# Own rows of a hybrid attention layer: plain float32 matmuls in two halves of the array in place of split weights, and weight transfers in pairs

## The chip, the cores and the metric

The kernel runs on the 8 NeuronCores of one Trainium2 chip, as one program without any exchange between the cores. Its time is the device time of the slowest core, in microseconds (us). TensorE is PE in the profile (PEld is its weight load), VectorE is DVE, ScalarE is ACT, GpSimd is POOL, SyncE is SP.

## The reference

One layer of a streaming encoder for two request groups (256 prompt tokens, 64 sample tokens), all float32, model width D = 2048:

```
xn = RMSNorm(x);  p = xn @ w_in                     # one wide input projection, split into
                                                    # mq mk mv mo mi mf | aq ak av iq ik iw | cq | gates
A: mLSTM with matrix memory (8 heads of 128)        # mq, mk, mv, mo, mi, mf
B: indexer picks top-k keys per query, then softmax attention on them (aq, ak, av, iq, ik, iw)
C: cross-attention to 256 memory tokens             # cq, and RMSNorm(mem) @ w_mem_kv
h = x + (sum_b sigmoid(gate_b) * (branch_b @ w_branch[b])) @ w_out
u = RMSNorm(h) @ w_up (2 x 5632 wide);  causal conv of width 3;  y = silu(gate) * value
out = RMSNorm(h + y @ w_down)
```

Keys, values, states and caches of all tokens are returned too. The answer needs float32 quality, so no operand may be rounded once and left so.

## The kernel before

**Rows.** A core owns R = 44 rows: 32 prompt and 8 sample tokens, and two earlier rows of each group for the convolution. `down` has RF = R - HALO = 42 of them. Everything that depends only on a core's own tokens (`own` jobs: `cq iq aq mq mo g br0..2 out up down`) is computed for these rows. Keys, values and the memory's projections are computed by every core for all tokens (`mem_k`, `mem_v`, `ctx` jobs `ak av mk mv`).

**Units.** All weights stream from HBM once per core, in NU = 588 units of 128 x 1024 floats (512 KB; the eight of `ak` have 688 columns). A job is one output block of 512 columns, and a unit of an own job holds two k tiles of it. 512 of the 588 units are own, 76 are not. `job_list` writes the order of the units by hand; the wide jobs are spread among own jobs by `mixed`. The order of the stages is: `mem_k` (units 0 to 15), `mem_v` among `cq`, `iq` (to 55), `ak`, `av`, `mk`, `mv` among `aq`, `g`, `mq`, `mo`, `br2` and part of `br1` (56 to 267), the rest of `br1`, then `br0`, `out`, `up`, `down` with own units alone (268 to 587).

**Buffers.** Units land in slots that `places()` hands out in advance: NR = 10 slots `w_raw` all the time, NX = 10 more (`w_raw_more`) after unit 263, when the x buffers are free, and NA = 4 (`w_raw_late`) after the last `out` unit. SP issues a unit's transfer when the slot's last unit was used by PE (`w_used`). Beside an `up` job SP also waits for a transpose of the job before the last (`s.turned`) before it sends two rows of state.

**Split.** A float32 product is made of float32r products, one pass each. ACT casts a unit to float32r (`w_hi`, line 907), DVE subtracts to get the rest (`w_lo`, line 1161, in the slot of the raw unit), both LEAD = 4 units ahead of PE. For own rows the stationary operand is [rows hi | rows lo], 2 x 44 = 88 columns, and the unit's weights are the moving operand: per k tile one matmul with `w_hi` and one with `w_lo`, each 512 columns into 88 rows of a bank (`own_unit`). For the wide jobs the kernel makes the three products hi x hi, lo x hi, hi x lo (`token_unit`, `feature_unit`).

**After a job.** ACT moves the bank to SBUF (`evict`, tile `out_tokens`), PE transposes and adds the two halves at once by four plain float32 matmuls with a doubled identity (`turn`: 88 x 128 stationary, 44 columns moving), and ACT or DVE takes the result out of bank TB (`take`). Each result that feeds a later own job is split again into hi and lo (`merge`, `gated`, `lo_part` and others).

**Order.** `schedule()` attaches steps to units (`AFTER`), and every engine runs, for each unit t, the unit's own work and then the steps of t. PE's line 559 is every matmul (`mm`), line 562 every transpose (`turn_`).

Of the kernel before, what the change touches and what calls it, by code (L numbers as in the profile page):

```python
# [15 lines left out]
F32R = mybir.dt.float32r  # L16
# [5 lines left out]
P = 128  # L22
# [19 lines left out]
H2 = 2 * R  # L42
KEYS = TP + PAST + TS
# [25 lines left out]
INPUTS = ("br0", "br1", "br2")  # L69

# [84 lines left out]

def places():
# [9 lines left out]
    slot, before, times = {}, {}, {}  # L166
    for u in range(NU):

        n = min((n for n in range(len(held)) if u <= until[n]), key=lambda n: -1 if held[n] is None else held[n])
# [5 lines left out]
SLOT, BEFORE, TIMES = places()  # L175
STATE_AT = {j.first + 3: j for j in JOBS if j.name == "up"}
FLOATS = {u: j.tiles * j.cols for j in JOBS for u in j.units}


def schedule():  # L180
# [23 lines left out]
    for j in JOBS:  # L204
        if j.kind == "own":
# [78 lines left out]
class Signals:  # L284


    def __init__(self, sem):
# [6 lines left out]
        self.states_in, self.conv_in, self.rows_in, self.x_gained, self.x_hi, self.x_st = (  # L294
            sem("states_in"), sem("conv_in"), sem("rows_in"), sem("x_gained"), sem("x_hi"), sem("x_st"))
# [4 lines left out]
        self.evicted, self.roped, self.turned, self.t_read, self.mem_k_out, self.ctx_out = (  # L300
            sem("evicted"), sem("roped"), sem("turned"), sem("t_read"), sem("mem_k_out"), sem("ctx_out"))
        self.c_scored, self.c_max, self.c_exp, self.c_inv, self.c_turned, self.c_pT, self.c_rows, self.c_backed = (
            sem("c_scored"), sem("c_max"), sem("c_exp"), sem("c_inv"), sem("c_turned"), sem("c_pT"), sem("c_rows"), sem("c_backed"))
        self.c_valued, self.c_hi, self.c_lo, self.if_turned, self.gates, self.rows = (
            sem("c_valued"), sem("c_hi"), sem("c_lo"), sem("if_turned"), sem("gates"), sem("rows"))
# [6 lines left out]
        self.q_prob, self.q_turned, self.q_pT, self.q_valued, self.q_hi, self.q_lo = (  # L312
            sem("q_prob"), sem("q_turned"), sem("q_pT"), sem("q_valued"), sem("q_hi"), sem("q_lo"))
# [6 lines left out]
        self.a_nums, self.a_gated, self.a_hi, self.a_lo, self.kw = (  # L320
            sem("a_nums"), sem("a_gated"), sem("a_hi"), sem("a_lo"), sem("kw"))
        self.state_psum, self.p_state, self.s_state, self.m_acc, self.m_hi, self.m_lo = (
            sem("state_psum"), sem("p_state"), sem("s_state"), sem("m_acc"), sem("m_hi"), sem("m_lo"))
        self.h_gain, self.h_hi, self.h_lo, self.h_square, self.conv_out = (
            sem("h_gain"), sem("h_hi"), sem("h_lo"), sem("h_square"), sem("conv_out"))
        self.u_in, self.gate_tanh, self.y_new, self.y_hi, self.y_lo = (
            sem("u_in"), sem("gate_tanh"), sem("y_new"), sem("y_hi"), sem("y_lo"))
# [7 lines left out]
def layer(nc, a, o):  # L335
    with ExitStack() as ctx:
# [47 lines left out]
        gth, ybuf = r("ffn_tanh", [4, RF]), r("y", [2, 4, RF])  # L384
        ccols, ustate, IIup = r("conv_cols", [4, 8 * FB]), r("u_last", [8 * FB, 2, 2]), r("combine_up", [R])
        hT, hg, x2st = r("h", [KT, R]), r("h_gained", [4, R]), r("h_parts", [KT, H2], F32R)
# [4 lines left out]
        xg, xcsq = r("x_own_gained", [KT, R]), r("x_square_sum", [3 * P])  # L391
# [3 lines left out]
        yst = r("y_parts", [FF // P, 2 * RF], F32R)  # L395
# [14 lines left out]
        hn, hnt = r("h_heads", [MH, R]), r("h_tokens", [MH // 2, P])  # L410
# [6 lines left out]
        mst = r("merged_parts", [KT, H2], F32R)  # L417
# [7 lines left out]
        xo, xst = r("x_own", [KT, R]), r("x_own_parts", [KT, H2], F32R)  # L425
# [10 lines left out]
        bst = [r(f"branch_parts{b}", [8, H2], F32R) for b in range(3)]  # L436
        over = Region(at, at + 2 * 8 * H2 * 4)
# [76 lines left out]
        def _(sp):  # L514
            sp.dma_start(gcols[:, :, :].rearrange("p g k -> p (g k)"), a["gain_cols"]).then_inc(s.gains_in, 16)
            for j in range(NU):
# [4 lines left out]
                if BEFORE[j] is not None:  # L521
                    sp.wait_ge(s.w_used, BEFORE[j] + 1)
# [1311 lines left out]
```

## Time and profile before

| | |
|---|---|
| median of 3 runs | 1044.86 us (1043.51 to 1093.01) |
| the profiled execution | 1047.3 us |
| its span on the slowest core (core 5) | 1045.5 us |
| spans of the cores | 1039.4 to 1045.5 us |
| bytes moved by a core | 321.65 MB, 308 GB/s over the span |
| PE, DVE, ACT busy | 913.5, 855.2, 741.4 us |

The profile is one execution. All its times are us from the first instruction. Matmuls are pipelined, so the length that is shown for one (0.39 us) is longer than the distance between the starts of two that follow each other; it is the distance that counts.

### The profile page before, as it was taken

What the parts mean: (1) busy time and instruction counts of PE and PEld (TensorE: products, weight loads), DVE (VectorE), ACT (ScalarE), POOL (GpSimd) and SP (SyncE); (2) the same over time, 40 slices, a digit from 0 to 9 for tenths busy, and PEclk for the clock granted to TensorE, in tenths of its full rate; (3) what the DMA queues carried; (4) which work ended last, traced back from release to release, by engine and by line L of the source; (5) the groups of instructions that cost most, each with busy time, mean ns of one, the idle gap of its engine ahead of it and who ended that gap; (6) DMA issues with size and microseconds to landing.
All of it is one profiled execution on the core that took longest, in us unless ns stands there. A gap on an engine that the chain in (4) does not pass through costs nothing.

```text
span 1045.5 us, 12687 instructions; the slowest of 8 cores (1039.4 to 1045.5 us)
## 1 busy us (share of the span) xinstructions
PE 913.5 (87%) x4371; PEld 634.5 (61%) x4371; DVE 855.2 (82%) x1107; ACT 741.4 (71%) x976; POOL 52.1 (5%) x80
## 2 busy tenths in 40 slices
PE   4989989999989999999998968877778777778776
PEld 4977758877757777777765745444444444434443
DVE  4969877689997878687799879888888888887776
ACT  5557686877666676665777768887787877766674
POOL 0200014330000000020000000000000000000000
PEclk9999999999999999999999988888888989999999
DMA  8999899987988999997999999999999999999993
GB/s 261 318 333 320 263 293 296 318 280 251 325 292 272 281 306 313 303 296 260 330 328 330 330 322 333 332 336 327 333 327 331 332 324 329 328 331 335 324 345 117
DMA packets 88951, 321.65 MB, mean 308 GB/s; under 512 B 10388, under 2 KB 10592, under 8 KB 88376
## 3 DMA queue, kind: packets, MB, share of 16 engines
q1 hardware_dynamic: 86488, 312.69, 91.7%
q0 software_dynamic: 2400, 8.16, 2.5%
q8 instruction: 35, 0.57, 0.2%
q14 instruction: 28, 0.23, 0.1%
HBM read 316.39 MB, written 4.42 MB: 307 GB/s over the span
## 4 chain that ended last, share of the span: by engine, by line
PE 48%; DMA 27%; DVE 15%; ACT 5%; issue 4%; SPq 0%; ACTq 0%; DVEq 0%
PE bank L559 47%; DMA w_raw<-in_w 26%; DVE w_lo L1161 9%; ACT w_hi L907 3%; DMA w_raw_more<-in_w 1%; ACT conv L1012 1%; PE bank L562 1%; DVE conv L1322 1%; DVE score L1416 1%; DVE conv L1316 1%; DMA mem_raw<-in_memT 1%; DVE top L1414 1%; DVE w_lo_late L1161 1%; DVE score L1404 0%; DVE w_lo_more L1161 0%
## 5 line engine op out<-in xcount | busy, mean ns | idle before, releaser
L1161 DVE TENSOR_TENSOR w_lo<-w_raw,w_hi 128x1024 fp32r<-128x1024 f32 (+1 forms) x449 | 535.6, 1226 | 116.4 <-ACT w_hi L907 113.3
L907 ACT CAST w_hi<-w_raw 128x1024 fp32r<-128x1024 f32 (+1 forms) x449 | 456.3, 1042 | 149.1 <-DMA w_raw<-in_w 88.3
L559 PE MATMUL bank<-w_hi,h_parts 128*88 128x512 f32 x352 | 158.6, 450 | 59.0 <-DVE w_lo L1161 27.4
L559 PE MATMUL bank<-w_hi,x_own_parts 128*88 128x512 f32 x336 | 136.1, 405 | 7.7 <-DVE w_lo L1161 7.4
L559 PE MATMUL bank<-w_lo,x_own_parts 128*88 128x512 f32 x336 | 132.2, 393 | 0.0
L559 PEld LDWEIGHTS bank<-w_hi,h_parts 128*88 128x88 f32 x352 | 60.0, 170 | 117.7 <-DVE w_lo L1161 43.9
L1161 DVE TENSOR_TENSOR w_lo_more<-w_raw_more,w_hi 128x1024 fp32r<-128x1024 f32 x83 | 99.1, 1220 | 17.0 <-ACT w_hi L907 16.3
L907 ACT CAST w_hi<-w_raw_more 128x1024 fp32r<-128x1024 f32 x83 | 85.7, 1047 | 23.8 <-DMA w_raw_more<-in_w 21.8
L559 PE MATMUL bank<-w_hi,y_parts 128*84 128x512 f32 x176 | 76.7, 436 | 25.2 <-DVE w_lo L1161 13.5
L559 PE MATMUL bank<-w_lo,h_parts 128*88 128x512 f32 x180 | 78.9, 439 | 0.0
L1161 DVE TENSOR_TENSOR w_lo_late<-w_raw_late,w_hi 128x1024 fp32r<-128x1024 f32 x56 | 66.9, 1221 | 13.1 <-ACT w_hi L907 12.9
L559 PEld LDWEIGHTS bank<-w_hi,x_own_parts 128*88 128x88 f32 x336 | 51.9, 154 | 37.3 <-DVE w_lo L1161 15.5
L559 PE MATMUL bank<-w_hi,x_hi 128*128 128x512 f32 (+2 forms) x192 | 71.7, 373 | 3.0 <-DVE w_lo L1161 2.7
L907 ACT CAST w_hi<-w_raw_late 128x1024 fp32r<-128x1024 f32 x56 | 57.9, 1046 | 18.8 <-DMA w_raw_late<-in_w 15.3
L559 PE MATMUL bank<-w_hi,x_lo 128*128 128x512 f32 (+2 forms) x192 | 69.9, 364 | 0.0
L559 PE MATMUL bank<-w_lo,x_hi 128*128 128x512 f32 (+2 forms) x192 | 69.7, 363 | 0.0
L559 PEld LDWEIGHTS bank<-w_hi,y_parts 128*84 128x84 f32 x176 | 27.7, 157 | 65.2 <-DVE w_lo L1161 30.0
L559 PEld LDWEIGHTS bank<-w_lo,x_own_parts 128*88 128x88 f32 x336 | 52.0, 155 | 20.2
L559 PE MATMUL bank<-mem_hi,w_hi 128*128 128x256 f32 x128 | 37.4, 292 | 13.1 <-DVE w_lo L1161 13.1
L559 PE MATMUL bank<-w_lo,y_parts 128*84 128x512 f32 x110 | 45.6, 415 | 0.0
L559 PEld LDWEIGHTS bank<-w_hi,x_hi 128*128 128x128 f32 x192 | 36.6, 190 | 12.9 <-DVE w_lo L1161 5.7
L559 PEld LDWEIGHTS bank<-consts,out_tokens 88*128 88x128 f32 x296 | 39.4, 195 | 7.7 <-ACT out_tokens L956 3.8
(334 smaller groups left out, 1429.1 us busy)
## 6 DMA issues: line engine op xcount, KB each, us to landing
w_raw<-in_w SPq DMA_DIRECT2D x441, 512.0 KB, 9.8
w_raw_more<-in_w SPq DMA_DIRECT2D x83, 512.0 KB, 15.8
w_raw_late<-in_w SPq DMA_DIRECT2D x56, 512.0 KB, 16.5
w_raw<-in_w SPq DMA_DIRECT2D x8, 344.0 KB, 8.4
mem_raw<-in_memT SPq DMA_DIRECT2D x4, 512.0 KB, 11.0
x_raw<-in_xT SPq DMA_DIRECT2D x2, 1024.0 KB, 12.7
mem_kT<-in_cache_mem_kT POOLq DMA_DIRECT2D x1, 1024.0 KB, 13.8
cache_mem_v<-in_cache_mem_v POOLq DMA_DIRECT2D x1, 1024.0 KB, 18.1
```

What stands on the lines that cost most here:

```text
L559: return pe.matmul(out, lhsT, rhs, start=first, stop=last)
L562: return pe.transpose(out, in_, ident[0:in_.shape[0], 0:in_.shape[0]])
L907: act.copy(whi[:, u % NH, 0:FLOATS[u]], raw_of(u)).then_inc(s.w_hi, 1)
L1012: act.activation(cb[:, j.i % 2, f, :], in_[:, f, HALO:R], ACT.Identity, bias=ccols[:, 3, k:k + 1], scale=ccols[:, 2, k:k + 1])
L1161: dve.tensor_tensor(lo_of(u), raw_of(u), f32(whi[:, u % NH, 0:FLOATS[u]]), ALU.subtract).then_inc(s.w_lo, 1)
L1316: own_.did(dve.scalar_tensor_tensor(c[:, f, :], u[:, f, 1:R - 1], ccols[:, 1, k0 + f:k0 + f + 1], c[:, f, :], ALU.mult, ALU.add))
L1322: last = dve.scalar_tensor_tensor(c[:, f, :], u[:, f, 0:R - 2], ccols[:, 0, k0 + f:k0 + f + 1], c[:, f, :], ALU.mult, ALU.add)
L1414: own_.did(dve.max(top8[0:H2, :], score[0:H2, :]))
L1416: own_.did(dve.match_replace(score[0:H2, :], top8[0:H2, :], score[0:H2, :], TAKEN))
```

## The change

Own rows are no longer split. Their stationary operand is plain float32 of 44 (`down`: 42) columns; even k tiles are multiplied in the left half of the array (output rows from 0), odd ones in the right half (output rows from ODD = 64), with the raw unit as the moving operand. An own unit is then two float32 matmuls of 512 columns. The halves of a bank, now rows 0 to 43 and 64 to 107, are added later. ACT's cast and DVE's subtraction run for the 76 wide units alone; PE waits for the transfer's own semaphore (`raw_in`) in an own unit. All later splits of own results (`own_parts`, `merge`, `gated`, `a_gate`, the low parts of `c_back` and `q_values`) go; scale factors move into `evict`.

For the 33 own jobs in ADDED (all but `out`, `up`, `down`) `turn` is four real transposes of 108 x 128, and a new DVE step `add` sums the halves from TB into `out_tokens`; `take` reads there, one unit later. `out`, `up` and `down` keep the matmul with the doubled identity.

Weights from unit 16 on come two units to a transfer of 1 MB (282 pairs, `w_pairs`, 8 KB in a row per partition, into two neighbouring slots); the eight units of `ak` and the first 16 stay single. A pair is sent when both of its slots are free. The ring of ten slots so looks 9 units ahead in place of 10 until unit 263.

```diff
...
+PAIRS = unit_pairs(16)
+ALONE = [u for u in range(NU) if u not in PAIRS and u - 1 not in PAIRS]
...
+    pairs = ([(n, n + 1) for n in range(0, NR, 2)] + [(NR, NR + 1), (NR + 3, NR + 4), (NR + 5, NR + 6), (NR + 7, NR + 8)]
+             + [(n, n + 1) for n in range(NR + NX, NR + NX + NA, 2)])
...
+            p = min((p for p in pairs if u + 1 <= min(until[n] for n in p)), key=lambda p: max(-1 if held[n] is None else held[n] for n in p))
+            before[u] = max(held[n] for n in p)
...
-            put(j.last + late + 0, ("take", j))
-            if j.name in ("br0", "out"):
-                put(j.last + late + 2, ("merge", j))
+            if j.name in ADDED:
+                put(j.last + late, ("add", j))
+            put(j.last + late + (j.name in ADDED), ("take", j))
...
+                elif j in PAIRS:
+
+                    n = SLOT[j]
+                    t, n = (raw, n) if n < NR else (raw_x, n - NR) if n < NR + NX else (raw_a, n - NR - NX)
+                    sp.dma_start(t[:, n:n + 2, :], a["w_pairs"][PAIRS.index(j)]).then_inc(raw_in[SLOT[j]], 16)
...
-                m = 2 * RF if j.name == "down" else H2
-                out = G[j.banks[0]][0:m, :]
-                for k in range(2):
-                    kt_ = 2 * n + k
-                    if kt_ % 4 == 0 and j.i == 0 and j.name in ("out", "up", "down"):
-                        pe.wait_ge(s.m_lo if j.name == "out" else s.h_lo if j.name == "up" else s.y_lo, kt_ // 4 + 1)
-                    c = slice(k * NC, k * NC + NC)
-                    mm(out, st[:, kt_, 0:m], whi[:, u % NH, c], kt_ == 0, False)
-                    last = mm(out, st[:, kt_, 0:m], lo_of(u)[:, c], False, kt_ == j.nk - 1)
+                m = RF if j.name == "down" else R
+                if n % 2 == 0 and j.i == 0 and j.name in ("out", "up", "down"):
+                    pe.wait_ge(s.merged if j.name == "out" else s.h_gain if j.name == "up" else s.y_new, n // 2 + 1)
+                pe.wait_ge(raw_in[LANDS[u]], 16 * TIMES[u])
+                for k, at in enumerate((0, ODD)):
+                    last = mm(G[j.banks[0]][at:at + m, :], st[:, 2 * n + k, 0:m], raw_of(u)[:, k * NC:k * NC + NC],
+                              n == 0, 2 * n + 2 == j.nk)
...
-                    last = mm(TB[:, f * w:f * w + w], gs[0:m, j.n % 2, f * P:f * P + P], both)
+                    x = gs[0:m, j.n % 2, f * P:f * P + P]
+                    last = turn_(TB[:, f * P:f * P + m], x) if j.name in ADDED else mm(TB[:, f * w:f * w + w], x, both)
...
-                act.wait_ge(raw_in[SLOT[u]], 16 * TIMES[u])
-                if u >= NH:
-                    act.wait_ge(s.w_used, u - NH + 1)
-                act.copy(whi[:, u % NH, 0:FLOATS[u]], raw_of(u)).then_inc(s.w_hi, 1)
+                if u not in SPLIT_NO:
+                    return
+                n = SPLIT_NO[u]
+                act.wait_ge(raw_in[LANDS[u]], 16 * TIMES[u])
+                if n >= NH:
+                    act.wait_ge(s.w_used, SPLIT_UNIT[n - NH] + 1)
+                act.copy(whi[:, n % NH, 0:FLOATS[u]], raw_of(u)).then_inc(s.w_hi, 1)
...
-                dve.tensor_tensor(lo_of(u), raw_of(u), f32(whi[:, u % NH, 0:FLOATS[u]]), ALU.subtract).then_inc(s.w_lo, 1)
-
-            def lo_part(out, x, hi, done):
-                dve.tensor_tensor(out, x, f32(hi), ALU.subtract).then_inc(done, 1)
+                if u not in SPLIT_NO:
+                    return
+                n = SPLIT_NO[u]
+                dve.wait_ge(s.w_hi, n + 1)
+                dve.tensor_tensor(lo_of(u), raw_of(u), f32(whi[:, n % NH, 0:FLOATS[u]]), ALU.subtract).then_inc(s.w_lo, 1)
...
+            def add(j):
+
+                dve.wait_ge(s.turned, j.n + 1)
+                halves = TB[:, :].rearrange("p (f e t) -> p f t e", f=4, e=2)
+                dve.tensor_reduce(own_turned(j), halves[:, :, 0:R, :], AX.X, ALU.add).then_inc(s.added, 1)
...
```

PE among the units of `ak` (an own unit, the transposes of an own job, a sum for the norm, then a unit of `ak`). `x_own_parts` are the own rows as hi and lo, `x_own_gained` the same rows unsplit, `x_square_sum` a sum for the norm, `x_hi`, `x_lo` the tokens of all. Before:

```order
L559 MATMUL bank<-w_hi,x_own_parts 88x512
L559 MATMUL bank<-w_lo,x_own_parts 88x512
L559 MATMUL bank<-consts,out_tokens 128x44 x4
L559 MATMUL bank<-consts,x_square_sum 128x1 x3
L559 MATMUL bank<-w_hi,x_hi 128x344
L559 MATMUL bank<-w_hi,x_lo 128x344
```

And now:

```order
L601 MATMUL bank<-w_lo,x_sample_parts 128x344
L601 MATMUL bank<-w_raw,x_own_gained 44x512 x4
L604 MATMUL bank<-consts,out_tokens 128x108 x4
L601 MATMUL bank<-consts,x_square_sum 128x1 x3
L601 MATMUL bank<-w_hi,x_hi 128x344
L601 MATMUL bank<-w_hi,x_lo 128x344
```

The order of the steps is the same; each own matmul now writes 44 rows of one half, and what stands before and after it uses the whole width of the array. In PE's order of the changed kernel there are 107 such stretches of whole-width work among the own units ahead of `out`: 60 hold a wide unit, 47 only transposes or other small steps.

DVE where the indexer picks its keys (`MAX`, `MATCH_REPLACE` on `score`), between units of `g` and `mk`. Before:

```order
L1404 SCALAR_TENSOR_TENSOR score<-relu,index_weights,score 88x576 x2
L1409 TENSOR_TENSOR score<-score,admissible 88x576
L1161 TENSOR_TENSOR w_lo<-w_raw,w_hi 128x1024 x2
L1414 MAX top_147<-score 88x8
L1416 MATCH_REPLACE score<-top_147,score 88x576
L1161 TENSOR_TENSOR w_lo<-w_raw,w_hi 128x1024 x3
```

And now:

```order
L1415 SCALAR_TENSOR_TENSOR score<-relu,index_weights,score 88x576 x4
L1420 TENSOR_TENSOR score<-score,admissible 88x576
L1191 TENSOR_TENSOR w_lo<-w_raw,w_hi 128x1024
L1292 TENSOR_REDUCE out_tokens<-bank 128x176
L1425 MAX top_144<-score 88x8
L1427 MATCH_REPLACE score<-top_144,score 88x576
```

Most subtractions are gone from between the steps, and the new sum of the halves (line 1292) stands among them.

## Rows read from the trace of the kernel before

**Rows 1.** The page: slowest core, granted clock and traffic in 40 slices.
```profile
span 1045.5 us, 12687 instructions; the slowest of 8 cores (1039.4 to 1045.5 us)
...
PEclk9999999999999999999999988888888989999999
...
GB/s 261 318 333 320 263 293 296 318 280 251 325 292 272 281 306 313 303 296 260 330 328 330 330 322 333 332 336 327 333 327 331 332 324 329 328 331 335 324 345 117
```

**Rows 2.** Busy time by stretch, core 5; then clock, DMA share, GB/s.
```profile
0.00:132.00 132.00, 115.57 (x703) 97.87 (x704) 101.56 (x130) 81.27 (x102) 6.59 (x15) 0.99 0.95 300
132.00:522.00 390.00, 381.34 (x1935) 286.43 (x1933) 309.33 (x340) 270.57 (x364) 42.72 (x60) 1.00 0.92 294
522.00:1028.00 506.00, 407.17 (x1694) 245.05 (x1694) 434.20 (x624) 383.54 (x506) 2.76 (x5) 0.93 1.00 330
```

**Rows 3.** DMA issues: count, KB of each, us from issue to landing.
```profile
w_raw<-in_w SPq DMA_DIRECT2D x441, 512.0 KB, 9.8
...
w_raw_late<-in_w SPq DMA_DIRECT2D x56, 512.0 KB, 16.5
```

**Rows 4.** The chain that ended last, 250 to 360 us: start, length, what.
```profile
250.74 3.50 DVE w_lo L1161 x3
...
310.62 20.52 PE bank L559 x94
331.52 23.51 PE bank L559 x114
```

**Rows 5.** What PE's weight loads waited for, 56 to 522 us: total, times, longest.
```profile
PEld bank L559 <- DVE w_lo L1161: 22.3, 29, 2.4
PEld bank L559 <- issue: 11.9, 34, 0.6
```

**Rows 6.** Matmuls in order of time from 301.3 us: start, length (PE).
```profile
301.40 0.39 PE L559 MATMUL bank<-w_lo,x_own_parts 128*88 128x512 f32 x1
301.63 1.16 PE L559 MATMUL bank<-akT,a_qT 128*88 128x512 f32 x4
302.60 0.45 PE L559 MATMUL bank<-w_hi,x_own_parts 128*88 128x512 f32 x1
```

**Rows 7.** Matmuls from 138.8 us, around scores in two array halves (PE).
```profile
138.85 0.39 PE L559 MATMUL bank<-w_hi,x_own_parts 128*88 128x512 f32 x1
139.08 0.40 PE L559 MATMUL bank<-w_lo,x_own_parts 128*88 128x512 f32 x1
139.41 1.08 PE L559 MATMUL bank<-mem_kT,c_qT 128*64 128x256 f32 x8
140.42 0.46 PE L559 MATMUL bank<-w_hi,x_own_parts 128*88 128x512 f32 x1
140.72 0.39 PE L559 MATMUL bank<-w_lo,x_own_parts 128*88 128x512 f32 x1
```

**Rows 8.** Matmuls from 197 us: the turn of an own job (PE).
```profile
197.34 0.39 PE L559 MATMUL bank<-w_lo,x_own_parts 128*88 128x512 f32 x1
197.57 0.98 PE L559 MATMUL bank<-consts,out_tokens 88*128 88x44 f32 x8
198.38 0.44 PE L559 MATMUL bank<-w_hi,x_own_parts 128*88 128x512 f32 x1
```

**Rows 9.** Matmuls from 530.7 us: four transposes of 108 rows (PE).
```profile
530.75 0.59 PE L562 MATMUL bank<-consts,h_tokens 108*128 108x108 f32 x4 [0.62 <-DVE h_tokens L1509]
531.11 0.46 PE L559 MATMUL bank<-w_hi,branch_parts 128*88 128x512 f32 x1
```

**Rows 10.** The chain that ended last, from 1015 us on.
```profile
1015.52 17.39 DMA w_raw<-in_w
...
1032.94 1.06 ACT w_hi L907
...
1034.02 1.24 DVE w_lo L1161
...
1035.31 1.17 PE bank L559 x4
```

More of the change, by code:

```diff
@@ L42 @@
 H2 = 2 * R
+ODD = 64
+HB, HF = ODD + R, ODD + RF
 KEYS = TP + PAST + TS
@@ L153, with unit_pairs @@
 OWN = [j for j in JOBS if j.kind == "own"]
+FLOATS = {u: j.tiles * j.cols for j in JOBS for u in j.units}
+def unit_pairs(u):
+    starts = []
+    while u < NU - 1:
+        if FLOATS[u] == FLOATS[u + 1] == UC:
+            starts.append(u)
+            u += 1
+        u += 1
+    return starts
+PAIRS = unit_pairs(16)
+ALONE = [u for u in range(NU) if u not in PAIRS and u - 1 not in PAIRS]
 def places():
@@ L166, in places @@
     slot, before, times = {}, {}, {}
+    pairs = ([(n, n + 1) for n in range(0, NR, 2)] + [(NR, NR + 1), (NR + 3, NR + 4), (NR + 5, NR + 6), (NR + 7, NR + 8)]
+             + [(n, n + 1) for n in range(NR + NX, NR + NX + NA, 2)])
     for u in range(NU):
+        if u - 1 in PAIRS:
+            continue
+        if u in PAIRS:
+            p = min((p for p in pairs if u + 1 <= min(until[n] for n in p)), key=lambda p: max(-1 if held[n] is None else held[n] for n in p))
+            before[u] = max(held[n] for n in p)
+            count[p[0]] += 1
+            for e in range(2):
+                slot[u + e], times[u + e], held[p[e]] = p[e], count[p[0]], u + e
+            continue
         n = min((n for n in range(len(held)) if u <= until[n]), key=lambda n: -1 if held[n] is None else held[n])
@@ L175 @@
 SLOT, BEFORE, TIMES = places()
+LANDS = {u: SLOT[u - 1 if u - 1 in PAIRS else u] for u in range(NU)}
 STATE_AT = {j.first + 3: j for j in JOBS if j.name == "up"}
-FLOATS = {u: j.tiles * j.cols for j in JOBS for u in j.units}
 def schedule():
@@ L470, in layer, with own_turned @@
         heads = lambda ap, n: ap.rearrange("p (h c) -> p h c", h=n)
-        ROWS = [H2 if j.name != "down" else 2 * RF for j in OWN]
+        ROWS = [HB if j.name != "down" else HF for j in OWN]
+        SCALE = {"br0": 0.25, "br1": 0.5, "br2": 0.5, "out": 1.0, "down": 0.5}
+        SPLIT_NO = {u: n for n, u in enumerate(u for j in JOBS if j.kind != "own" for u in j.units)}
+        SPLIT_UNIT = {n: u for u, n in SPLIT_NO.items()}
+        ADD_NO = {j.n: n for n, j in enumerate(j for j in OWN if j.name in ADDED)}
+        def own_turned(j):
+            return heads(gs[:, j.n % 2, 0:4 * R] if j.name in ADDED else TB[:, 0:4 * R], 4)
         INPUT = {"br0": 0, "br1": 1, "br2": 2}
@@ L640, in sums @@
                     pe.wait_ge(s.own_squares, 1)
-                    last = mm(M[0][0:H2, 0:1], sqd[:, :], one)
+                    last = mm(M[0][0:HB, 0:1], sqd[:, :], one)
                 elif i == 2:
@@ L651, in sums @@
                     pe.wait_ge(s.h_square, 1)
-                    last = mm(M[0][0:H2, 0:1], sqd[:, :], one)
+                    last = mm(M[0][0:HB, 0:1], sqd[:, :], one)
                 last.then_inc(s.summed, 1)
@@ L671, in turn @@
                     pe.wait_ge(s.consts_in, 16)
-                m, w, both = (2 * RF, RF, II42[0:2 * RF, :]) if j.name == "down" else (H2, R, II)
+                m, w, both = (HF, RF, II42[0:HF, :]) if j.name == "down" else (HB, R, II)
                 if j.name == "up":
@@ L1275, in take @@
                     if b == 0:
-                        dve.sem_inc(s.m_acc, 1)
+                        dve.wait_ge(s.kw, 1)
+                        dve.tensor_tensor(mst[:, four, :], sum_, part[:, :, :], ALU.add).then_inc(s.merged, 1)
                 elif j.name == "out":
@@ L1776, in lay_out @@
 def lay_out(x):
+    weights = weight_units(x)
     tokens = np.concatenate([x["x_prompt"][0], x["x_sample"][0]])
```

223 lines of the change are left out of this document (91 added, 132 removed).

## The prediction, made before the changed kernel ran

> **What bounds the kernel now.** I read the page's slices first, then the stretches, then the chain and PE's own waits. The slices of traffic [rows 1] show two regimes: from the first slice to about the twentieth the rate moves between 251 and 333 GB/s, and from then on it stays at 322 to 345 until the last. The stretches give sums [rows 2]: from 522 to 1028 us the DMA engines are busy all the time (share 1.00) at 330 GB/s, while PE, DVE and ACT have room. Transfers there are issued 16.5 us before they land, in the first ring 9.8 us [rows 3], so they queue behind each other. That half is bound by bytes, and the change moves the same bytes. Before 522 us the DMA is not full (294 GB/s from 132 us on). There the reader is to see PE: the chain that ended last [rows 4] runs through PE without a break for 20.5 and 23.5 us from 310 us on, and only around 250 us, where the indexer's steps share DVE, through DVE's subtractions. PE's weight loads waited 22.3 us for `w_lo` in all of 56 to 522 us [rows 5]. So of the 466 us, PE had nothing to do for want of split weights in at most 22.
>
> The DVE and ACT columns tempt to another reading. Over 500 units no longer need 1.24 us of DVE and 1.06 us of ACT each [rows 10], more than 600 us of DVE work. But that work lies beside PE in the first half and beside the DMA in the second. What its removal is worth is the 22 us of waits, and the last unit's own split.
>
> **The change part by part.** All sums are made against the profiled execution, 1047.3 us with a span of 1045.5 us; the median of the runs is 2.4 us lower, and I take the change in us over to it.
>
> Own units. Before, four float32r matmuls that follow each other by 0.23 us [rows 7] are 0.92 us. A plain float32 matmul of 512 columns and one of 64 took 0.97 us together [rows 6], so one of 512 takes 0.86. Two of them in two halves take 0.86 if the halves run side by side and 1.72 if not. The trace has this geometry: the scores of branch C are four plain matmuls of 256 columns, alternately in rows 0 to 63 and 64 to 97, with different moving data, and the next matmul starts 1.01 us after the first [rows 7]. One after another they would need four times 0.43 us, 1.72. So the halves do overlap, and I take 0.86. 216 own units stand ahead of `out`: 216 x 0.06 = 13 us less PE.
>
> Crossing between half-width and whole-width work. The same rows show what a change of width costs. The last matmul before the scores starts at 139.08, so the scores could start at 139.31, and start at 139.41: 0.10. They should take 0.86 and take 1.01: 0.15. The matmul after them is followed after 0.30 in place of 0.23: 0.07. Together 0.32 us for one way there and back. Now each of the 107 whole-width stretches among own units ahead of `out` makes this crossing; 60 with a wide unit paid nothing before, since there own matmuls had 88 columns, and 47 small ones I count as paying the last 0.07 already: 60 x 0.32 + 47 x 0.25 = 31 us more PE. It's the dearest unknown of this sum. Its bounds are 0 us (the next unit's weights load ahead and hide it) and about 0.6 us for one, twice the row, if both halves must run dry each time: 0 to 60 us. I take the row, since it is the same pair of shapes beside the same neighbours.
>
> What these rows show agrees with the Trainium skill, TensorEngine Tiling (Array Packing), Key Properties: a change of tiling mode, not of the tile alone, drains TensorE. By its speedup table alone (twofold for a small dimension of 64) nothing would be charged for the crossings, and the sum would come out 31 us lower.
>
> Turns. The four matmuls with the doubled identity took 0.81 us (197.57 to 198.38) [rows 8]; four transposes of 108 rows took 0.36 (530.75 to 531.11) [rows 9], and those of the change have that shape. 33 x 0.45 = 15 us less PE. `out`, `up` and `down` keep their form, and lie in the half where PE has room.
>
> The new `add` on DVE: 33 reductions of 128 x 352. The trace lacks it. A subtraction of 1024 columns is 1.24 us, so one is under that and over nothing, at most 41 us of DVE in all, in stretches where DVE gives back far more. It stands between turn and take, and PE's next turn waits for that take. Jobs are eight units apart, `br` jobs four, 3.4 us; it's hidden. If DVE were still as full as around 250 us, it wouldn't be. ACT's evict of a bank gets a wait for the take of two jobs before, which is as old; ACT has given up 1.06 us per own unit, and nothing else stands behind it.
>
> Waits. Of the 22 us for `w_lo`, part was the DMA's. PE gets an own unit 2.3 us (one cast and one subtraction) sooner after landing, and its wide units' splits no longer queue. But the ring looks 9 units ahead in place of 10, and a unit lands with its neighbour, after 1 MB instead of 0.5. I take 12 of 22 as gone, bounds 22 gained and 5 lost. The 11.9 us for "issue" [rows 5] are PE's own and stay.
>
> Sum for PE ahead of `out`: -13 + 31 - 15 = +3. With the waits: -9.
>
> The second half. PE needs 0.86 us for a unit, the DMA 512 KB at 330 GB/s, 1.59 us. Casts, subtractions and `merge` steps leave, none of them late. No gain, and no loss while slots are enough: up to nine pairs are in hand against 19 single slots, and 16.5 us of queue [rows 3] are ten units. A pair makes one transfer of two; the bytes and the engines are the same. With the DMA share at 1.00 no idle time between transfers is left to close. I take 0 for it; the bounds are the highest and lowest full slices there, 345 and 322 GB/s [rows 1]: 506 x (1 - 330/345) = 22 us faster to 506 x (330/322 - 1) = 13 us slower.
>
> The end. Now a cast of 1.06, a subtraction of 1.24 and four matmuls stand behind the last landing [rows 10]. After it, both units of the last pair: 2.3 saved, 0.86 added, -1.5 us.
>
> All: -9 - 1.5 = -10.5 us. 1047.3 - 10.5 = 1036.8 for a profiled execution, and 1044.86 - 10.5 = 1034 as the median, 1.0% faster. A measurement of this kernel can tell about 2% (1024 and 1066) from no change.
>
> **The rivals.** First, the crossings cost nothing, since PE's queue loads the next weights ahead. For: a load of weights is hidden under the running matmul everywhere in the fp32r stream, where the distance is a bare 0.23 us [rows 7]. Against: the 0.15 us that the scores lose. Then PE needs 28 us less, all 22 of waits may go as well, and the DMA becomes the bound: up to 522 us it moved 132 x 300 + 390 x 294 GB/s us = 154 MB, at 330 that is 468 us and some 8 for the start, 476. So 30 to 46 us are gained there: 1044.86 - 38 - 1.5 = 1005.
>
> Second, the rate of the byte-bound half rises with transfers of 1 MB: at 345 GB/s, the best slice [rows 1], 22 us: 1034 - 22 = 1012. Against it stands that this slice was reached with 512 KB. The rule comes from the Trainium skill, DMA: Bandwidth & Descriptors, Rules for kernel authors: at least 1 MiB per DMA for maximum bandwidth; the trace only shows engines that are already busy all the time.
>
> Third, slower: the clock. TensorE's granted clock falls below full speed from slice 24 on, with a mean of 0.93 in the second half [rows 1, 2], where PE waits for bytes. Every dip there ended by itself. The change makes PE's work shorter and puts it in bursts of two units. At half clock an own unit takes 1.72 us, and a turn (0.86, an eighth for each unit) 0.2, so 1.9 against the DMA's 1.59. If the clock stayed at half through the 264 units of `up` and `down`, it would cost 264 x 0.33 = 87 us: 1121. It decides only where the mean clock falls below (0.86 + 0.1) / 1.59 = 0.61. For: nothing in the trace runs half-width float32 for long. Against: at half clock PE would be busy throughout, and in the first half, where it is, the clock is 0.99 to 1.00 [rows 2].
>
> Fourth, the halves don't overlap over 512 columns as they do over 256: an own unit 1.72 us, 216 x 0.8 = 173 us in the first half and 0.13 + 0.1 us per unit in the second, some 70: near 1290. Against: the scores.
>
> Fifth, crossings at twice the row: 31 us more than the forecast, 1065.
>
> **How the numbers follow.** The forecast (1034, with its own range of 1024 to 1045 from crossings of 0.2 to 0.4 us and waits of 5 to 20) has 0.50. Free crossings 0.18, a faster DMA 0.10, dear crossings 0.12, the clock 0.07, serial halves 0.03. Faster by over 2% are the second and third of these and a tail of the forecast: 0.32. Slower by over 2%: clock, halves and a little of the dear crossings, 0.12. Within 2%: 0.56. Left out of the range are the clock and serial halves (0.10) and the lower part of the free crossings and of a faster DMA (0.08): 1002 to 1060.
>
> **What would show it.** Own matmuls with starts in the two halves some 0.01 us apart, and 0.86 us from one unit to the next where units follow each other; 0.1 to 0.15 us lost at each side of a wide unit; the last unit ahead of `out` done some 9 us sooner than now; 330 GB/s and share 1.00 after it; DVE and ACT less than half as busy as now; the slowest core's span near 1035. The prediction is wrong if the second half's rate moves, if the clock stays low there, or if stretches ahead of 522 us shrink to the DMA's 476.

## The result, and the profile after

The changed kernel takes 1030.5 us (median of 4 runs, 1028.6 to 1031.6), the kernel before 1044.2 us in the same comparison: ratio 0.986, interval 0.984 to 0.988. It is 13.7 us faster where 10.5 were forecast (1034). (Now and then a run of any kernel is some per cent longer on one or both dies at a lower clock; medians and ratios here are taken without such runs.) The profiled execution took 1030.1 us, span 1028.3.

The page's slices, slowest core, to hold against [rows 1]:

```profile
span 1028.3 us, 10606 instructions; the slowest of 8 cores (1018.6 to 1028.3 us)
...
PEclk9999999899999999999999999999999999999998
...
GB/s 277 325 335 251 269 262 304 329 236 249 314 340 304 290 294 330 301 301 277 322 324 337 349 334 338 342 345 331 341 346 339 342 344 349 327 344 347 333 342 140
```

The stretches (busy PE, PEld, DVE, ACT, POOL; clock, DMA share, GB/s), beside [rows 2]:

```profile
0.00:132.00 132.00, 114.13 (x682) 85.53 (x683) 73.44 (x107) 55.66 (x76) 6.71 (x15) 0.97 0.93 291
132.00:522.00 390.00, 379.72 (x1881) 209.21 (x1881) 125.81 (x192) 111.53 (x196) 31.91 (x60) 0.99 0.92 297
522.00:1010.00 488.00, 351.08 (x1636) 112.16 (x1634) 68.12 (x293) 64.78 (x170) 2.80 (x5) 0.99 1.00 340
```

DVE's busy time from 522 to 1010 us went from 420 to 68 us, and in 132 to 522 us from 309 to 126, and the first two stretches move 291 and 297 GB/s where they moved 300 and 294. The gain stands in the third line: 340 GB/s for 330. The last ten full slices of [rows 1] have a mean of 331 GB/s (324 to 345), here of 341 (327 to 349), at a DMA share of 1.00 in both.

Matmuls in order of time from 299.7 us (start, length; PE), beside [rows 6 to 9]:

```profile
299.69 0.39 PE L601 MATMUL bank<-w_lo,x_sample_parts 128*128 128x512 f32 x1
300.01 1.06 PE L601 MATMUL bank<-w_raw,x_own_gained 128*44 128x512 f32 x4
301.00 0.59 PE L604 MATMUL bank<-consts,out_tokens 108*128 108x108 f32 x4
301.52 1.92 PE L601 MATMUL bank<-w_raw,x_own_gained 128*44 128x512 f32 x8
303.38 1.09 PE L601 MATMUL bank<-akT,a_qT 128*88 128x512 f32 x2
```

Two own units at 301.52 and the way back end at 303.38: 1.86 us for two, so 0.86 each plus 0.14. (In the trace the two matmuls of a unit start 0.007 us apart, one in each half.) The unit at 300.01 needs 0.99, the wide matmul ahead of it 0.32 where 0.23 is its distance elsewhere.

The first wide matmul behind own units pays too. Before, where own work and wide work had full width, and after, around three own units:

```profile
325.27 0.40 PE L559 MATMUL bank<-w_lo,x_own_parts 128*88 128x512 f32 x1
325.50 0.39 PE L559 MATMUL bank<-w_hi,x_hi 128*128 128x512 f32 x1
325.73 0.39 PE L559 MATMUL bank<-w_hi,x_lo 128*128 128x512 f32 x1
```
```profile
293.13 0.39 PE L601 MATMUL bank<-w_lo,x_sample_parts 128*128 128x512 f32 x1
293.44 2.78 PE L601 MATMUL bank<-w_raw,x_own_gained 128*44 128x512 f32 x12
296.15 0.50 PE L601 MATMUL bank<-w_hi,x_hi 128*128 128x512 f32 x1
296.49 0.39 PE L601 MATMUL bank<-w_hi,x_lo 128*128 128x512 f32 x1
```

Over all cores from 56 us on, the medians are 0.32 us for the last wide matmul ahead of own units (0.23 before), 0.13 us more in the own units, and 0.34 for the first wide one behind them (0.23 before). So one visit to half width between wide units costs 0.09 + 0.13 + 0.10 = 0.32 us. The turn takes 0.52 with its own step back to half width, before 0.81.

The page's group of the new `add`, and the issues (count, KB, us to landing), beside [rows 3]:

```profile
L1292 DVE TENSOR_REDUCE out_tokens<-bank 128x176 f32<-128x352 f32 x33 | 17.2, 521 | 84.5 <-PE bank L604 84.5
...
w_raw<-in_w_pairs SPq DMA_DIRECT2D x216, 1024.0 KB, 11.1
w_raw_more<-in_w_pairs SPq DMA_DIRECT2D x36, 1024.0 KB, 20.2
w_raw_late<-in_w_pairs SPq DMA_DIRECT2D x30, 1024.0 KB, 21.3
```

The chain that ended last, at the longest wait of PE in 132 to 522 us (start, length, what):

```profile
185.74 3.21 PE bank L601 x22
188.95 0.02 issue
188.97 10.83 DMA w_raw<-in_w_pairs
...
199.82 0.02 ACT w_hi L952
...
200.78 0.69 ACT out_tokens L1003
201.47 0.04 issue
201.51 1.94 PE bank L601 x4
```

It's a loop: PE frees two slots at 188.95, SP sends the pair, it lands 10.83 us later, ACT's cast of a wide unit waits for it, and the eviction that PE's next job needs stands behind that cast. The pair's way makes up most of its length; from the landing to the end of the eviction ACT takes 1.7 us. While the pair is under way the DMA engines are full, and a quarter of their time goes to transfers that GpSimd issued from 182 us on (queue q0, the caches of the indexer's branch):

```profile
187.00:200.00 13.00, 11.02 (x61) 7.42 (x59) 2.14 (x8) 1.70 (x5) 0.00 (x0) 1.00 1.01 319
...
q0 software_dynamic: 308, 0.90, 25.1%
```

And the end, beside [rows 10]:

```profile
996.54 20.70 DMA w_raw<-in_w_pairs
1017.25 0.04 issue
1017.29 1.94 PE bank L601 x8
1019.23 0.02 issue
1019.25 0.61 ACT out_tokens L999
```

PE starts on the last data 0.04 us after they land, no longer 2.3 us (cast and subtraction).

Where the 17.7 us between the two spans (mean of the eight cores, 1042.4 and 1024.7) arose, by the transfers' records: 154.4 MB have arrived at 520.4 us before and 519.9 after (0.5); from there to 300 MB it takes 441.0 and 427.3 us (13.7); to the last landing 67.7 and 65.8 (1.9); from it to the end 13.3 and 11.7 (1.6).

### The profile page after: what moved, and what is told of

Read it like the earlier page. It is cut to its first block, busy times and chain, and to the rows that moved or that the text cites. A ratio compares the mean times of both kernels' runs of the same rounds, so it can differ in the third digit from the quotient of the medians.

```text
span 1028.3 us, 10606 instructions; the slowest of 8 cores (1018.6 to 1028.3 us)
## 1 busy us (share of the span) xinstructions
PE 854.7 (83%) x4239; PEld 410.4 (40%) x4239; DVE 270.4 (26%) x601; ACT 232.8 (23%) x443; POOL 41.4 (4%) x80
## 4 chain that ended last, share of the span: by engine, by line
PE 51%; DMA 46%; DVE 1%; ACT 1%; issue 1%; SPq 0%; ACTq 0%; DVEq 0%
PE bank L601 48%; DMA w_raw<-in_w_pairs 31%; DMA w_raw_more<-in_w_pairs 6%; DMA w_raw_late<-in_w_pairs 6%; PE bank L604 2%; DMA w_raw<-in_w 2%; DMA mem_raw<-in_memT 1%; DVE w_lo L1191 0%; ACT w_hi L952 0%; SPq L568 0%; DVE h_tokens L1516 0%; ACT L956 0%; ACT out_tokens L999 0%; ACT mem_hi L956 0%; DVE y_gained L1357 0%
## 5 line engine op out<-in xcount | busy, mean ns | idle before, releaser
L601 PE MATMUL bank<-w_raw,x_own_gained 128*44 128x512 f32 x672 | 164.1, 607 | 4.3 <-ACT out_tokens L1003 3.5
L601 PE MATMUL bank<-w_raw,h_gained 128*44 128x512 f32 x400 | 96.8, 603 | 43.6 <-DMA w_raw<-in_w_pairs 41.0
L1191 DVE TENSOR_TENSOR w_lo<-w_raw,w_hi 128x1024 fp32r<-128x1024 f32 (+1 forms) x76 | 90.6, 1198 | 158.3 <-ACT w_hi L952 157.9
L952 ACT CAST w_hi<-w_raw 128x1024 fp32r<-128x1024 f32 (+1 forms) x76 | 76.7, 1014 | 117.1 <-DMA w_raw<-in_w_pairs 73.5
L601 PE MATMUL bank<-w_raw,y_product 128*42 128x512 f32 x208 | 49.9, 599 | 27.8 <-DMA w_raw<-in_w_pairs 27.8
L601 PEld LDWEIGHTS bank<-w_raw,h_gained 128*44 128x44 f32 x400 | 22.3, 120 | 108.1 <-DMA w_raw<-in_w_pairs 48.2
L601 PEld LDWEIGHTS bank<-w_raw,x_own_gained 128*44 128x44 f32 x672 | 35.6, 119 | 70.8 <-issue 61.2
L601 PE MATMUL bank<-w_raw_more,h_gained 128*44 128x512 f32 x160 | 38.4, 600 | 18.9 <-DMA w_raw_more<-in_w_pairs 18.9
L601 PE MATMUL bank<-w_raw,branch_rows 128*44 128x512 f32 x160 | 39.2, 601 | 3.6 <-DMA w_raw<-in_w_pairs 3.6
L601 PEld LDWEIGHTS bank<-w_lo,x_hi 128*128 128x128 f32 x192 | 36.2, 188 | 5.4
L601 PEld LDWEIGHTS bank<-w_hi,x_lo 128*128 128x128 f32 x192 | 36.2, 189 | 4.0
## 6 DMA issues: line engine op xcount, KB each, us to landing
w_raw<-in_w_pairs SPq DMA_DIRECT2D x216, 1024.0 KB, 11.1
x_raw<-in_xT SPq DMA_DIRECT2D x2, 1024.0 KB, 10.5
```

The lines of the kernel that those rows point to most:

```text
L601: return pe.matmul(out, lhsT, rhs, start=first, stop=last)
L952: act.copy(whi[:, n % NH, 0:FLOATS[u]], raw_of(u)).then_inc(s.w_hi, 1)
L1191: dve.tensor_tensor(lo_of(u), raw_of(u), f32(whi[:, n % NH, 0:FLOATS[u]]), ALU.subtract).then_inc(s.w_lo, 1)
```

## The experiments

Five chips took part, and the kernel before took 1044.2 us on the first and 1055 to 1057 on the others (medians). So a time counts by its ratio to the kernel before on the same chip, and stages are compared within a row of chips. The last two columns are means over the cores: the first product of the numerator on PE (`v_tokens,decays`, with which the first half's work ends), and the time from 154.4 to 300 MB arrived with its rate, 145.6 MB by that time.

| run | chip | us | ratio to before | first product of the numerator | 154.4 to 300 MB |
|---|---|---|---|---|---|
| before, after | 1 | 1044.2, 1030.5 | 0.986 (0.984 to 0.988) | 519.9, 518.1 | 441.0 (330), 427.3 (341) |
| e1_pairs_alone | 2 | 1051.9 | 0.997 (0.996 to 0.998) | 529.4 | 434.1 (335) |
| e2_single | 2 | 1044.3 | 0.990 (0.988 to 0.992) | 516.3 | 443.3 (328) |
| e3_split_kept | 2 | 1043.1 | 0.989 (0.987 to 0.991) | 522.0 | 434.4 (335) |
| e4_late_pairs | 2 | 1032.2 | 0.978 (0.977 to 0.980) | 513.5 | 432.8 (336) |
| c_before | 3 | 1059.5 | one run | 524.6 | 445.4 (327) |
| c_after | 3 | 1040.8 | 0.985 (0.982 to 0.987) | 522.4 | 433.8 (336) |
| e5_wide_twos | 3 | 1050.9 | 0.993 (0.991 to 0.996) | 525.0 | 433.3 (336) |
| e7_pairs_4k | 3 | 1053.9 | 0.997 (0.995 to 0.999) | 524.8 | 443.7 (328) |
| c_late_pairs | 4 | 1032.9 | 0.978 (0.977 to 0.980) | 516.1 | 433.7 (336) |
| e8_fours | 4 | 1029.8 | 0.975 (0.973 to 0.977) | 515.8 | 432.3 (337) |
| e9_steps_first | 4 | 1037.4 | 0.983 (0.981 to 0.984) | 520.0 | 433.0 (336) |
| e10_less_data | 5 | 1036.1 | 0.981 (0.979 to 0.983) | 518.3 | other bytes |

**What made the second half faster?** Either the form of the transfers, or that ACT and DVE no longer read and write SBUF for the splits. The first four kernels cross the two. e1, on the kernel before:

```diff
-                sp.dma_start(raw_of(j), a["w"][j][:, 0:FLOATS[j]]).then_inc(raw_in[SLOT[j]], 16)
+                elif j in PAIRS:
...
+                    sp.dma_start(t[:, n:n + 2, :], a["w_pairs"][PAIRS.index(j)]).then_inc(raw_in[SLOT[j]], 16)
```

> The kernel before with one part of the change alone: units sent two to a transfer of 1 MB (8 KB in a row per partition); weights of own units are still split by ACT and DVE, PE works as before. The changed kernel took 1030.5 us and the kernel before 1044.5; nearly all of the difference arose behind 522 us, where the transfers ran at 340 GB/s in place of 330 (167 MB, some 15 us). Theory T (the transfer's form: 8 KB pieces, half as many descriptors, sets the rate): 340 GB/s behind 522 us here too, so some 15 us off the second half, nothing off the first, 1030 to 1033. Rival S (the casts and subtractions of ACT and DVE, 6.2 times 512 KB of SBUF traffic per unit, had slowed the writes of the transfers into SBUF, and their removal is the gain): 330 GB/s, 1043 to 1047. In the first half I expect 0 to +3 us by either, from the ring that looks 9 units ahead in place of 10.

e2, on the changed kernel:

```diff
-PAIRS = unit_pairs(16)
+PAIRS = unit_pairs(NU)
```

> The changed kernel with every unit sent alone again (512 KB, 4 KB in a row per partition, ring of ten single slots); the rest of the change stays. Theory T (the form of the transfer sets the rate of the second half): 330 GB/s behind 522 us, the 15 us come back there, 1041 to 1046 less what the first half wins. Rival S (less SBUF traffic of ACT and DVE is the gain): 340 GB/s stay, 1028 to 1031. First half: if the waits of PE at 70 us (5.3 us) and 198 us (3.6 us) of the changed kernel come from the later landing of a 1 MB pair, they shrink, and the first half ends 3 to 8 us sooner than in the changed kernel; if they come from the order of steps on ACT and DVE alone, it ends within 1 us of it.

e3, on the changed kernel:

```diff
-        SPLIT_NO = {u: n for n, u in enumerate(u for j in JOBS if j.kind != "own" for u in j.units)}
+        SPLIT_NO = {u: n for n, u in enumerate([u for j in JOBS if j.kind != "own" for u in j.units] + list(range(268, NU)))}
...
+                if u in SPLIT_NO:
+                    pe.wait_ge(s.w_lo, SPLIT_NO[u] + 1)
```

> The changed kernel, with pairs, in which ACT still casts and DVE still subtracts for every own unit from 268 on (the result goes to w_hi and nobody reads it; PE multiplies the raw unit but waits for DVE's step, so that the slot isn't refilled under it). This puts the SBUF traffic of the splits back beside the paired transfers. Theory T: 340 GB/s stay behind 522 us, 1030 to 1032 (ACT and DVE need less than 1.4 us a unit, and a unit lands every 1.55 us). Rival S: the rate falls towards 330 GB/s, 1040 to 1045. A share for each would lie between.

e4, on the changed kernel:

```diff
-PAIRS = unit_pairs(16)
+PAIRS = unit_pairs(264)
```

> The changed kernel with units alone up to unit 263 and pairs from 264 on, so each half has the form that theory T and the ring favour. Second half as in the changed kernel by either theory (340 GB/s). First half: if pairs cost the waits at 70 and 198 us, it ends 3 to 8 us sooner and the time is 1023 to 1028; if pairs had instead helped the rate there too (T applied to the first half, where 291 and 297 GB/s are moved at a DMA share of 0.92 to 0.93), it ends up to 4 us later, 1031 to 1035; within 1 us if neither.

The stretch from 522 to 1010 us of e1, e2, e3 and e4, the slowest core of each (columns as above):

```profile
522.00:1010.00 488.00, 394.43 (x1656) 238.93 (x1655) 417.54 (x610) 365.22 (x495) 2.76 (x5) 0.93 1.00 334
```
```profile
522.00:1010.00 488.00, 365.68 (x1574) 93.96 (x1570) 68.10 (x293) 64.79 (x170) 2.80 (x5) 0.99 1.00 328
```
```profile
522.00:1010.00 488.00, 375.74 (x1628) 114.19 (x1626) 417.07 (x600) 363.30 (x479) 2.80 (x5) 0.94 1.00 334
```
```profile
522.00:1010.00 488.00, 345.85 (x1579) 108.78 (x1579) 65.35 (x279) 64.19 (x169) 2.80 (x5) 0.99 1.00 337
```

e2 has almost no splits and runs at 328; e3 has all of them and runs at 334. On this chip pairs are worth 10.5 us of that stretch (e2 against e4, 443.3 to 432.8), the splits' traffic 1.6 (e3 against e4). Theory T holds, S is left with about an eighth. What T said of whole times failed for e1: 3 us faster, not 12 or more, though its second half is as fast as e3's. Ahead of 522 us it loses: its numerator starts at 529.4 us, that of c_before on another chip at 524.6, where 0 to 3 us later was expected.

In e4, and in e2, the first half is quicker than with pairs: PE's waits between 56 us and the numerator are 11.1 and 13.1 us, in e3, with pairs there, 19.2; the changed kernel had 15.6 on its chip. (Mean of the cores. A wait is what lies between two starts beyond 0.05 us and the time of the first record's columns, where that is over 0.3 us; 512 columns count 0.21 us for a matmul with split weights and 0.43 for each of the two records of a plain float32 one.) On the same chip, from PE's release of a slot to the landing of its next unit (units 56 to 261), it takes 8.0 us on average with units alone (e4) and 9.6 in pairs (e3). 1.0 us of the difference is the first slot's wait until the second is free; from issue to landing it is 8.0 and 8.5. The medians on a page (9.8 us in [rows 3], 11.1 above) mix both halves and don't show this. The time, 0.978 of before, is below the changed kernel's 0.985 and 0.986, about 7 us.

**Is it the size of the transfer, or the row?** e7, on the changed kernel:

```diff
-        "w": weights[ALONE], "w_pairs": np.stack([weights[u:u + 2].transpose(1, 0, 2) for u in PAIRS]),
+        "w": weights[ALONE], "w_pairs": np.stack([weights[u:u + 2] for u in PAIRS]),
...
-                    sp.dma_start(t[:, n:n + 2, :], a["w_pairs"][PAIRS.index(j)]).then_inc(raw_in[SLOT[j]], 16)
+                    sp.dma_start(t[:, n:n + 2, :], a["w_pairs"][PAIRS.index(j)].rearrange("e p c -> p e c")).then_inc(raw_in[SLOT[j]], 16)
```

> The kernel before, unchanged, for its trace on the same chip as the three that follow. Whole runs of it on the last chip took 1056 us where the first chip gave 1044.5, so stages are compared within one chip. By theory T (the form of the transfers sets the rate when nothing waits for PE) its rate behind 522 us is that of the changed kernel with single transfers on such a chip, 326 to 330 GB/s, and the same as with the splits left out.

> The changed kernel, unchanged, on the same chip as its variants. Expected: 0.983 to 0.988 of the kernel before; its rate behind 522 us 336 to 341 GB/s.

> The changed kernel, transfers still of two units (1 MB), but the two units of a pair lie apart in memory, so that a partition's row is two pieces of 4 KB. Theory T1 (the piece of 8 KB is what moves faster: in the trace a packet of 8 KB takes 383 ns, two of 4 KB 393): the rate behind 522 us falls back by some 2.5%, and the time rises by 11 to 15 us. Theory T2 (fewer transfers, each twice as large, is the gain): the rate stays and the time is within 2 us of the changed kernel's.

The same stretch in c_before, c_after and e7:

```profile
522.00:1010.00 488.00, 394.41 (x1636) 238.93 (x1635) 415.83 (x605) 367.62 (x490) 2.76 (x5) 0.92 1.00 327
```
```profile
522.00:1010.00 488.00, 347.84 (x1628) 112.36 (x1626) 69.91 (x297) 65.71 (x172) 2.80 (x5) 0.99 1.00 333
```
```profile
522.00:1010.00 488.00, 343.16 (x1614) 111.85 (x1612) 69.00 (x294) 64.89 (x171) 2.80 (x5) 0.99 1.00 328
```

It's the row. With 1 MB transfers of 4 KB pieces the rate falls back to 328 GB/s (443.7 us for the 145.6 MB, c_after 433.8, c_before 445.4) and nearly the whole gain of the change is gone, 1.2% of 1.5%. The transfers' records say the same: in c_after a packet of 8 KB takes 389 ns on average at 610 to 800 us (387 to 392 by core), in e7 one of 4 KB 200 ns, so 400 for 8 KB; in c_before, with transfers of 512 KB, one of 4 KB takes 200 ns too. In e7 the two pieces also lie in two places of HBM; that the units sent alone have the same packet time speaks against the place as the cause.

**Does a larger row give more?** e8 sends four units at once from 336 on, on top of e4, and the last two alone:

```diff
+QUADS = list(range(336, NU - 8, 4))
+SIZE = {**{u: 2 for u in range(264, 336, 2)}, **{u: 4 for u in QUADS}, **{u: 2 for u in range(QUADS[-1] + 4, NU - 2, 2)}}
...
+                    sp.dma_start(t[:, n:n + SIZE[j], :], src).then_inc(raw_in[SLOT[j]], 16)
```

> The changed kernel with units alone up to unit 263 and pairs from 264 on, a second time, on the same chip as its two variants. It took 0.978 of the kernel before; 0.976 to 0.981 again.

> The kernel with units alone to 263 and pairs from 264, and from unit 336 on four units to a transfer (2 MB, 16 KB in a row per partition) into four neighbouring slots, with the last eight units as three pairs and two alone. If each doubling of the piece gives as much as the one from 4 KB to 8 KB (2.5% of the rate), the 244 units from 336 come 9 us sooner; if 8 KB was already enough (a packet is 8 KB at most in the traces, 309 ns at the median), nothing; I expect 0 to 3 us. The two units alone at the end shorten the work behind the last landing by one own unit, 0.9 us. Rival: groups of four look only 13 and then 9 units ahead in place of 17, and the waits of PE at the first down unit or the merge grow into gaps of the transfers: up to 5 us slower.

From 200 to 300 MB, e8 needs 295.5 us, c_late_pairs 297.0: 0.5%, a fifth of the first doubling. But e8's cores range from 293.8 to 298.8 and those of c_late_pairs from 296.3 to 297.6, so this gain isn't shown beyond the spread. The work behind the last landing takes 10.7 us for 11.8. The ratio is 0.975 against 0.978; the intervals just touch. No other version here has a lower one. PE's clock shows the other side, hidden under the DMA: in bursts of four units its mean is 0.89 from 610 to 1000 us, in c_late_pairs 0.98.

**What do the crossings cost?** e5, on the changed kernel:

```diff
-                due = max(due, taken + 1)
+                pass
+            due += due % 2 if len(ctx_jobs) else 0
```

> The changed kernel with the wide units of the first half in twos, at the same mean density: between units 16 and 268 the place where a unit of one kind follows the other is there 61 times in place of 119, so 29 stretches of half-width work fewer. The rest is the same. If a stretch costs the 0.32 us of my prediction, the first half ends 9 us sooner; by the 0.09 us each way that the trace of the changed kernel shows beside a wide unit, 5 us; if what is lost there is hidden by waits for data anyway, 0. Rival: two wide units in a row let the ring of ten slots run full, and the own units behind them run it empty: waits for landings grow and the first half ends up to 5 us later.

Sorted by the start of each matmul, from 56 us to the numerator, PE's work without waits is 448.3 us in c_after and 436.9 in e5, of which some 3 belong to matmuls that e5 does outside that stretch. Some 8 us for 30 visits fewer (204 changes between own units and other work, now 145): 0.28 each, near the 0.32 of the distances. But the waits went from 18.1 to 32.1 us, the time rose by 10 us, and 154.4 MB arrived at 532.6 us, not 524.4. Neither theory named the cause. PE's own waits from 226 us on, in e5 (total, times, longest), and one of them with ACT's side of it:

```profile
PE bank L602 <- ACT out_tokens L1004: 7.1, 9, 0.8
PE bank L602 <- DVE w_lo L1192: 5.1, 3, 2.4
```
```profile
254.59 0.69 ACT L1004 ACTIVATE out_tokens<-bank,own_rms 108x512 f32<-108x512 f32 x1 [1.42 <-PE bank L602]
...
255.33 1.92 PE L602 MATMUL bank<-w_raw,x_own_gained 128*44 128x512 f32 x8 [0.79 <-ACT out_tokens L1004]
```

While a wide job holds banks 1 to 3, all own jobs share bank 0, and the next one must wait until ACT has emptied it, 0.95 us by the starts. The line that e5 takes out put a wide unit behind the last unit of each own job, and that unit had covered the eviction. The experiment took away a cover with the crossings, so its time is no price for them; its work is.

**What are the first half's waits?** e9, on e4, for ACT and DVE alike:

```diff
-                if t + LEAD < NU:
-                    split(t + LEAD)
                 for stage, arg in steps_of(stages, t):
                     stage(arg)
+                if 60 <= t < NU - LEAD:
+                    split(t + LEAD)
```

> The kernel with units alone to 263 and pairs from 264, in which ACT and DVE do the steps of a unit (evict, add, take and others) ahead of the cast and subtraction for the wide unit four later, from unit 60 on, where they did them behind it. In the traces a cast stands in ACT's queue waiting for a landing with an evict behind it that PE waits for: 3.65 us at 198 us of the changed kernel, 2.0 us at 195 us here, 1.6 and 1.9 at 160 to 166 us. If that order makes these waits, 4 to 6 us go from the first half and the time is 4 to 6 us shorter. Rival: the waits are for the landings themselves (in 132 to 522 us the transfers are under way 98% of the time), which come no sooner; then the wait only moves to the next wide unit, and steps ahead of the cast may delay the cast: within 1 us, or up to 3 us slower.

4.5 us slower than c_late_pairs, somewhat beyond the rival's 3. The waits for `out_tokens` and `c_probs` are gone, and those for `w_lo` take more than their place:

```profile
PE bank L601 <- DVE w_lo L1193: 12.6, 10, 2.6
```

e10, on the changed kernel:

```diff
+HALVED = [u for u in PAIRS if 56 <= u < 226 and KIND[u] == KIND[u + 1] == "own"]
...
+                    k = 1 if j in HALVED else 2
+                    sp.dma_start(t[:, n:n + k, :], a["w_pairs"][PAIRS.index(j)][:, 0:k, :]).then_inc(raw_in[SLOT[j]], 16)
```

> The changed kernel, from which 53 of the own units between 56 and 226 aren't sent: of a pair of two own units only the first is transferred, and PE multiplies by its weights twice. So 26.5 MB less is sent there, and the own rows of those jobs are computed with wrong weights; the number and kind of instructions on PE, ACT and DVE is the same. In the changed kernel PE waits 15 to 18 us between 56 us and the first product of the numerator (at 522 us), nearly all before 226 us. If landings stand behind these waits (also where the wait is for DVE's w_lo or ACT's out_tokens, whose cast stood waiting for a landing), they shrink to 3 to 6 us and the first half ends 10 to 14 us sooner. If they come from the chains of steps between ACT, DVE and PE themselves, they stay within 3 us. The clock should stay high without them, for another 1 to 3 us. Behind 226 us no difference by either but the earlier start.

Neither. 27.8 MB less arrive (293.7 for 321.5), in 132 to 226 us the DMA share falls to 0.74, and the waits of 18.1 us (c_after, another chip) only to 14.3; the time is 0.981 of before, 4 to 5.5 us under the changed kernel's 0.985 and 0.986. The wait at 198 us has shrunk to 0.6 us, the one at 71 us has stayed at 4.9, and one of 4.7 us has come up at 154 us:

```profile
139.51 6.69 PE bank L604 x32
146.20 0.02 issue
146.21 12.18 DMA w_raw<-in_w
...
158.41 0.04 ACT w_hi L955
...
159.08 0.47 ACT c_values L1096
```

Again the loop: PE frees a slot, and what is sent for it lands 12 us later, though fewer weights were queued. The mean share of 0.74 misleads here. In the stretch of that landing the engines are full, and more than half of their time goes to the outputs of `mem_k` and `mem_v`, 2 MB that GpSimd issued at 145 us (queue q0):

```profile
146.00:160.00 14.00, 9.40 (x50) 3.15 (x46) 5.78 (x9) 6.69 (x14) 0.49 (x1) 0.90 1.01 268
...
q0 software_dynamic: 416, 2.10, 55.8%
```

At 60 to 76 us, around the wait that stayed, the share is 1.01 as well, just behind the last tokens' load at 56 and 57 us. So e10 took bytes away on average and left these bursts. Taking away weights was worth 4 us of waits; that the bursts of other transfers make the rest is what the traces suggest, and no run moved them to show it.

## Why the prediction was near, and where it missed

**What bounds each half** held: share 1.00 and bytes behind 522 us, PE ahead of it, but for bursts in which the DMA engines are full there too.

**The second half, "I take 0 for it"**, is the step that failed: 13.7 us to 300 MB and 1.9 more to the last landing. The sentence "With the DMA share at 1.00 no idle time between transfers is left to close" is right and doesn't say what it was used for: a busy engine can still move its bytes faster in longer rows. The bounds from the slices (22 us gained) held it. My second rival, 345 GB/s and 1012, was this case, with a chance of 0.10, and I put it on the transfer's size. By its own last lines the prediction was wrong here, as the second half's rate moved. The Trainium skill, DMA: Bandwidth & Descriptors, Rules for kernel authors, asks for 1 MiB per DMA; e7 has that and runs at 328 GB/s, so here not the size per DMA counted but the 8 KB row.

**The first half, -9**, came to 1.8 us by the numerator's start and 0.5 by bytes. PE's time from 56 us to there, mean of the cores, before and after: own units 183.8 and 176.2; wide 205.1 and 215.0; turns 21.1 and 13.3; other steps 40.2 and 41.8; waits 13.7 and 15.6. So the work gave 3.8 us, where the forecast had 3 more to pay, and the waits cost 1.9, where it had 12 to gain.

- Own units at 0.86 us: as forecast. The halves overlap.
- Crossings, 0.32 each: as forecast, 0.32 beside wide units. What the sum had too low is an own unit before: 0.97 us on average (183.8 by 190), not the 0.92 of an undisturbed row, so more was saved.
- Turns, 0.45 each: 0.30 (7.8 us for the 26 in that stretch), since the step back to half width stands in the 0.52.
- `add` hidden: as forecast, 0.52 us each, and no wait of PE names it.
- Waits, "I take 12 of 22 as gone": wrong in sign, and inside the bound of 5 lost. The 22.3 us of [rows 5] are waits of weight loads, which run ahead; PE itself waited 13.7 us in all, so 22 were never there to gain. After the change the long ones pass through the loop of the ten slots while the DMA engines are full, and pairs lengthen that loop: e4, with units alone, has 11.1 us of waits.

**The end, -1.5**: 1.6.

**The clock** (third rival) went the other way: 0.99 in the second half for 0.93.

So 1034 was near because two misses of opposite sign met: the first half gave 8.5 us less than forecast by bytes, the second 15.6 more. That makes 17.7 us between the profiled executions; between the medians it is 13.7, since the profiled execution of before lay 3.1 us above its median and that of after 0.4 below. That the forecast came so close was luck.

## What to carry to other kernels

Where transfers set the time at full DMA share, look at the length of the row per partition before the size of the transfer: 4 to 8 KB gave 2.2 to 2.4%, 8 to 16 KB perhaps another 0.5%. Use large groups where the ring is long (20 slots), and small ones where PE frees slots just in time (10 slots). Relieving an engine shortens a wait only if that engine is what the wait's chain passes through; read the chain at the wait, back to the release of the slot, before a share of it is booked as gain. And read the DMA share of the few us in which the awaited transfer was under way, by queue: a mean over the stage hides a burst.

## What the runs showed of the hardware

- A DMA share of 1.00 doesn't tell the rate: on the first chip 330 and 341 GB/s both have it, on the third 327, 328 and 336.
- Chips differ: the kernel before took 1044.2 us on one and 1055 to 1057 on four others; its rate from 154.4 to 300 MB was 330 GB/s on the first and 327 on the one of the others where its trace was taken. A kernel must be compared within one chip.
- A visit to half width between wide float32r matmuls costs 0.32 us: 0.09 in the last wide matmul ahead, 0.13 in the half-width units, 0.10 in the first wide one behind.
- Transfers issued by GpSimd share the DMA engines with SP's: while 2 MB of outputs were under way (e10, 146 to 160 us, share 1.01) a unit of weights landed 12.2 us after its issue; the mean of e10's transfers of 512 KB from 56 us to 522 is 5.5.
- PE's mean clock in the byte-bound half was 0.92 to 0.94 whenever ACT and DVE split each unit (c_before, e1, e3), with two-half float32 matmuls too, 0.99 with raw units alone or in pairs (e2, e4, c_after), and 0.89 in bursts of four (e8). No run shows a cost of it: e3, at 0.94, needs 1.6 us more for the 145.6 MB than e4, at 0.99, its splits' own traffic included.
